# Casting cached keys on GpSimd and turning them in bfloat16

**Trace summary.** The page is one execution under the profiler, slowest core; times in us unless marked ns, Lnnn a source line. Parts: engine busy times, 40 slices in busy tenths (PEclk is TensorE's granted clock), DMA queues, the critical chain, the costliest instruction groups (busy, mean ns, idle before and its releaser), DMA issues.

```text
span 2860.9 us, 41638 instructions; the slowest of 8 cores (2831.1 to 2860.9 us)
## 1 busy us (share of the span) xinstructions
PE 2065.9 (72%) x12721; PEld 1118.7 (39%) x12721; DVE 1708.8 (60%) x2933; ACT 1325.7 (46%) x2683; POOL 451.1 (16%) x855
## 2 busy tenths in 40 slices
PE   4537269999376998955634399979585467799985
PEld 2213124445143444332213144456353266654444
DVE  1885939692434958486884785954524332265955
ACT  2244247573344757425343285754333321166844
POOL 3010002230000313010000031320101022222322
PEclk9758569999586999966757599989585656689997
DMA  9999943899740547473554167656465766656776
GB/s 157 178 126 147 141 60 145 175 209 190 97 118 30 175 160 228 169 181 81 133 113 147 54 207 210 224 205 218 80 183 95 186 251 255 257 190 212 218 216 217
DMA packets 134387, 474.74 MB, mean 166 GB/s; under 512 B 15795, under 2 KB 77533, under 8 KB 102787
## 3 DMA queue, kind: packets, MB, share of 16 engines
q1 hardware_dynamic: 68123, 314.74, 34.5%
q0 software_dynamic: 63024, 151.83, 30.0%
q10 hardware_dynamic: 3024, 5.51, 0.6%
HBM read 501.31 MB, written 156.33 MB: 230 GB/s over the span
## 4 chain that ended last, share of the span: by engine, by line
PE 42%; DVE 20%; DMA 15%; issue 12%; ACT 5%; SPq 4%; DVEq 1%; POOL 1%; ACTq 0%; POOLq 0%
PE ps L1128 15%; PE ps L1751 10%; DMA wslot<-wsc 5%; DVE ffn_P_c0t L1897 4%; DMA od_S_cst<-c 4%; PE ps L1146 4%; DVE ffn_P_act L1906 2%; DMA tile<-xp 2%; PE ps L2204 2%; DVE yT_P L1083 2%; DVE ev_P_cc L1536 2%; PE ps L998 1%; PE ps L2086 1%; DVE hT L1047 1%; PE ps L1286 1%
## 5 line engine op out<-in xcount | busy, mean ns | idle before, releaser
L1128 PE MATMUL ps<-hT,wslot 128*128 128x512 bf16 (+1 forms) x4760 | 919.2, 356 | 88.8 <-DMA wslot<-wsc 38.6
L1128 PEld LDWEIGHTS ps<-hT,wslot 128*128 128x128 bf16 x4760 | 443.5, 102 | 550.6 <-issue 116.6
L1536 DVE SCALAR_TENSOR_TENSOR ev_P_cc<-ev_P_ub,cbp,ev_P_cc 128x512 f32<-128x512 f32 x480 | 326.3, 746 | 0.5
L1860 ACT ACTIVATE ffn_P_c0t<-ps,ffnp 128x512 f32<-128x512 f32 x352 | 277.2, 788 | 90.3 <-DVE ffn_P_act L1906 90.1
L1751 PE MATMUL ps<-ffn_P_act,wslot 128*128 128x512 bf16 x1408 | 317.1, 382 | 0.3
L1900 DVE SCALAR_TENSOR_TENSOR ffn_P_c0t<-ffn_P_up,ffnp,ffn_P_c0t 128x512 f32<-128x512 f32 x352 | 264.4, 751 | 38.0 <-DVE ffn_P_c0t L1897 1.8
L1083 DVE TENSOR_TENSOR yT_P<-yT_P,rstd_post 128x512 f32<-128x512 f32 x128 | 86.8, 689 | 308.1 <-ACT rstd_post L1033 308.1
L1897 DVE SCALAR_TENSOR_TENSOR ffn_P_c0t<-ffn_P_up,ffnp,ffn_P_c0t 128x512 f32<-128x512 f32 x352 | 262.6, 746 | 5.2 <-ACT ffn_P_c0t L1860 4.8
L1857 ACT COPY ffn_P_up<-ps 128x512 f32<-128x512 f32 x352 | 206.5, 587 | 8.7 <-PE ps L1128 8.7
L1751 PEld LDWEIGHTS ps<-ffn_P_act,wslot 128*128 128x128 bf16 x1408 | 138.2, 98 | 168.3 <-issue 7.1
L1708 POOL COPY ffn_P_up<-hal 128x4 f32<-128x4 f32 x176 | 88.2, 501 | 535.1 <-ACT sq L1160 377.3
(11 more groups left out here) (334 smaller groups left out, 2892.3 us busy)
## 6 DMA issues: line engine op xcount, KB each, us to landing
wslot<-wsc SPq DMA_DIRECT2D x205, 1024.0 KB, 7.6
s_kv<-c POOLq DMA_DIRECT2D x128, 510.0 KB, 9.6
od_S_cst<-c SPq DMA_DIRECT2D x16, 2048.0 KB, 9.9
wsc<-w_up POOLq DMA_DIRECT2D x20, 1024.0 KB, 122.5
od_S_cst<-c SPq DMA_DIRECT2D x16, 1024.0 KB, 6.4
s_kv<-c POOLq DMA_DIRECT2D x32, 504.0 KB, 8.8
wslot<-wsc SPq DMA_DIRECT2D x20, 768.0 KB, 8.8
wslot<-wsc SPq DMA_DIRECT2D x25, 512.0 KB, 7.1
```

The source lines that it names most:

```text
L1128: mm = pe.e.matmul(ps[0:M, 0:T], lhsT=w[:, k, col0:col0 + M], rhs=N.hT[:, k, 0:T], start=(k == 0), stop=(k == 7))
L1536: ins = dve.e.scalar_tensor_tensor(out=cc, in0=uj, scalar=N.cbp[:, c, j:j + 1], in1=cc, op0=ALU.mult, op1=ALU.add)
L1860: act.e.activation(out=cd, in_=psv, func=AF.Identity, bias=N.ffnp[:, ch, prow + 3:prow + 4], scale=N.ffnp[:, ch, prow + 2:prow + 3]).then_inc(
```

**Starting point.**

- median of 3 runs: 2906.95 us (2873.33 to 3000.31)
- profiled execution: 2862.53 us, span 2860.9 us
- spans of the 8 cores: 2831.1 to 2860.9 us
- busy: PE, DVE, ACT, POOL: 72%, 60%, 46%, 16%
- chain that ended last: PE 42%, DVE 20%, DMA 15%, issue 12%
- of it, DMA od_S_cst<-c: 4%
- PE, transposes of the cached keys (L2204): 416 of them, 416 ns mean, 94.2 us busy, 42.2 us idle before them, for DMA od_S_cst<-c

**Reference program.**

```python
def dilated_attn(q, kv_full, offset, window, dilation, bias):
    J = window // dilation + 1
    pos = offset + jnp.arange(Lq, dtype=jnp.int32)
    idx = pos[:, None] - dilation * jnp.arange(J, dtype=jnp.int32)[None, :]
    ...
        kv_sel = kv_full[:, ib]
        s = jnp.einsum('bqhd,bqjhd->bqhj', qb, kv_sel[:, :, :, 0]).astype(jnp.float32) + bias_hj[None, None]
        s = jnp.where(vb[None, :, None, :], s, -jnp.inf)
        lse = jax.nn.logsumexp(s, axis=-1)
        p = jnp.exp(s - lse[..., None])
        o = jnp.einsum('bqhj,bqjhd->bqhd', p.astype(qb.dtype), kv_sel[:, :, :, 1])
```

**Change tried.** The values get two buffers, used by turns. A buffer for the keys in bfloat16, `kc`, and an identity in bfloat16 are added; they and the second value buffer lie where the prompt's keys and values lay. GpSimd now casts each part's keys, then its values. TensorE turns `kc` instead of `cst`, with bfloat16 in PSUM, and waits for GpSimd's cast instead of for the load. SyncE's refill of `cst` waits for GpSimd's casts alone.

```diff
-            B.vc, B.kTc = A.buf("od_S_vc", [128, 13, 256], BF16), A.buf("od_S_kTc", [128, 26, 128], BF16)
+            B.vc, B.kTc = [A.buf("od_S_vc0", [128, 13, 256], BF16)], A.buf("od_S_kTc", [128, 26, 128], BF16)
+            K = Arena(nc, keys, mark)
+            B.vc.append(K.buf("od_S_vc1", [128, 13, 256], BF16))
+            B.kc, B.identb = K.buf("od_S_kc", [128, 13, 256], BF16), K.buf("od_S_identb", [128, 128], BF16)
...
             if b:
-                sp.wait_ge(N["pe_odd"], ("ct", b - 1, 8))
                 sp.wait_ge(N["pool_odd"], ("vca", b - 1))
...
             if b:
-                sp.wait_ge(N["pe_odd"], ("ct", b - 1, 22))
                 sp.wait_ge(N["pool_odd"], ("vcb", b - 1))
...
+        wait_border(N, pool, place)
+        pool.e.tensor_copy(out=B.identb[:], in_=N.ident[:]).then_inc(*up("identb"))
         for b in range(16):
             pool.wait_ge(N["ld_ca"], (b, 1))
             if b:
-                pool.wait_ge(N["pe_odd"], ("cpv", b - 1))
-            pool.e.tensor_copy(out=B.vc[:, 0:5, :], in_=B.cst[:, 0:5, 256:512]).then_inc(*up(("vca", b)))
+                pool.wait_ge(N["pe_odd"], ("ct", b - 1, 8))
+            pool.e.tensor_copy(out=B.kc[:, 0:5, :], in_=B.cst[:, 0:5, 0:256]).then_inc(*up(("kca", b)))
+            if b >= 2:
+                pool.wait_ge(N["pe_odd"], ("cpv", b - 2))
+            pool.e.tensor_copy(out=B.vc[b % 2][:, 0:5, :], in_=B.cst[:, 0:5, 256:512]).then_inc(*up(("vca", b)))
             pool.wait_ge(N["ld_cb"], b)
-            pool.e.tensor_copy(out=B.vc[:, 5:13, :], in_=B.cst[:, 5:13, 256:512]).then_inc(*up(("vcb", b)))
+            if b:
+                pool.wait_ge(N["pe_odd"], ("ct", b - 1, 22))
+            pool.e.tensor_copy(out=B.kc[:, 5:13, :], in_=B.cst[:, 5:13, 0:256]).then_inc(*up(("kcb", b)))
+            pool.e.tensor_copy(out=B.vc[b % 2][:, 5:13, :], in_=B.cst[:, 5:13, 256:512]).then_inc(*up(("vcb", b)))
...
+def half_bank(ps):
+
+    return ps[:, 0:256].bitcast(BF16)
...
-            mm = pe.e.transpose(out=ps[:, j * 128:(j + 1) * 128], in_=B.cst[:, tl, hp * 128:(hp + 1) * 128], identity=N.ident[:])
+            mm = pe.e.transpose(out=half_bank(ps)[:, j * 128:(j + 1) * 128], in_=B.kc[:, tl, hp * 128:(hp + 1) * 128], identity=B.identb[:])
...
     for b in range(16):
-        pe.wait_ge(N["ld_ca"], (b, 1))
+        pe.wait_ge(N["pool_odd"], "identb")
+        pe.wait_ge(N["pool_odd"], ("kca", b))
         pe_cache_turn(N, pe, b, CT[:3])
         if b:
             pe_cache_values(N, pe, accs, b - 1)
-        pe.wait_ge(N["ld_cb"], b)
+        pe.wait_ge(N["pool_odd"], ("kcb", b))
         pe_cache_turn(N, pe, b, CT[3:])
```

More of the change, by code:

```diff
@@ L2215, in pe_cache_values @@
         for tl in range(13):
-            pe.e.matmul(num[:, 8 * b:8 * b + 8], lhsT=B.vc[:, tl, h * 64:(h + 1) * 64], rhs=ptv[:, h, 8 * tl:8 * tl + 8],
+            pe.e.matmul(num[:, 8 * b:8 * b + 8], lhsT=B.vc[b % 2][:, tl, h * 64:(h + 1) * 64], rhs=ptv[:, h, 8 * tl:8 * tl + 8],
                         start=False, stop=True, skip_group_check=True)
@@ L2330, in act_cache @@
             act.wait_ge(N["pe_odd"], ("ct", b, j0))
-            act.e.copy(out=B.kTc[:, j0:j0 + n, :], in_=N.bank(("ct", b, j0))[:, 0:n * 128].rearrange("p (j k) -> p j k", k=128)).then_inc(
+            act.e.copy(out=B.kTc[:, j0:j0 + n, :], in_=half_bank(N.bank(("ct", b, j0)))[:, 0:n * 128].rearrange("p (j k) -> p j k", k=128)).then_inc(
                 *N.frees(("ct", b, j0), "act_odd", ("ct", b, j0)))
@@ L2423, in dve_cache @@
             dve.wait_ge(N["pe_odd"], ("ct", b, j0))
-            dve.e.tensor_copy(out=B.kTc[:, j0:j0 + n, :], in_=N.bank(("ct", b, j0))[:, 0:n * 128].rearrange("p (j k) -> p j k", k=128)).then_inc(
+            dve.e.tensor_copy(out=B.kTc[:, j0:j0 + n, :], in_=half_bank(N.bank(("ct", b, j0)))[:, 0:n * 128].rearrange("p (j k) -> p j k", k=128)).then_inc(
                 *N.frees(("ct", b, j0), "dve_odd", ("ct", b, j0)))
```

**After the run.** The changed kernel takes 2855.56 us (median of 6 runs, 2850.16 to 2898.42) against 2870.57 us for the kernel before, run on the same chip (median of 6). The ratio leaves out runs in which one die was granted a lower clock and the time was longer, so it says 11 us where the two medians lie 15 apart. The median of 2906.95 us that was known ahead came from three runs that lay 127 us apart; 25 further runs of the kernel before have a median of 2868.98 us.

What follows compares the result with a forecast made beforehand. The prediction took the cache loop as paced by the large part's refill: a round of 9.3 + 3.8 + 0.4 = 13.5 us against 13.62, about -4 us in all. It forecast 2890 us, 2855 to 2935, without deriving that from the sum.

Steps and rivals of the forecast that it cites:

- loads pace the loop and TensorE's savings stay off the path: Samples' cache loop, about 220 us: TensorE mostly waits for loads, so little of its bfloat16 saving reaches the end.
- the refill costs 3.8 us of casts where 3.4 us of turning stood: Large part's staging buffer: refill waits for two GpSimd casts, 2 x 1.89 us, instead of TensorE; 0.4 us more a sample.
- the small load would queue behind the large one, and the large one land sooner: Cache loop's loads: with the small load's loop open, it queues second; the large load's landing is taken as 9.3 us.
- The sum: Cache loop: 16 x (-0.1) us with a shorter way through the last sample, about -4 us, between -15 and +15.
- 0.4 us of overhead: Last term of the cache loop's round, 9.3 + 3.8 + 0.4 = 13.5 us, between 12.8 and 14.4.
- a shorter way through the last sample: End of the cache loop: counted with 16 x (-0.1) us to reach about -4 us; no size of its own.
- the small load's loop: Smaller part's load: waits for 2.5 us of casts instead of the previous sample's products and 1.25 us; its loop opens.
- there is little room below, as the loop already moves 240 to 290 GB/s: Cache loop: even a round at 290 GB/s saves some 2 us, 35 us in all.
- The level: Whole kernel's time: 2890 us, 2855 to 2935; within 2% 0.93, faster by over 2% 0.03, slower 0.04.
- The way to the other side: GpSimd's casts and VectorE's evictions: large part's casts 5 us or more, round 2 us longer, kernel about 2925 us; slower 0.04.

**Why the prediction was wrong in level and in size, and what of its mechanism held.**

**Main cause.** The kernel became 11 us shorter (ratio 0.9961, 0.9944 to 0.9978) because the values have two buffers, not because the keys are cast by GpSimd or turned in bfloat16. With the second value buffer alone, in the kernel before, the ratio was 0.996 (0.9943 to 0.9976). With everything but that buffer it was 1.0031 (0.9992 to 1.007): casts of the keys and bfloat16 turns (the transposes of the keys on TensorE) by themselves bring nothing. With one buffer the small load of a sample (part a of the staging buffer) waits for a cast of the values, the cast for TensorE's products of the sample before, those for the turn, the turn for the small load before. That ring is 13.6 us in the kernel before. Two buffers open it. What is left is the large load (part b, 2 MB) plus the time that its staging buffer is held, 13.02 us a round against 13.63, mean of 8 cores; 15 rounds of it are 9.2 us, which is how much shorter the loop is.

**That loads pace the loop and TensorE's savings stay off the path: right.** TensorE's turning fell from 94.2 to 49.7 us and its wait rose. With float32 turns put back and the rest of the change kept, the ratio to the kernel before was 0.9971, some 3 us from the changed kernel's 0.9961 and not told from it.

**That the refill costs 3.8 us of casts where 3.4 us of turning stood: right.** The two casts of the large part took 1.89 and 1.85 us, 3.74 us in the chain.

**That the small load would queue behind the large one, and the large one land sooner: right, but its size was missed.** The sum put the landing at 9.3 us and 0.4 us of overhead, a round of 13.5 us. Landing measured 8.95 us (9.7 before) and the overhead about 0.3 us, so a round is 13.0. Half a microsecond a round was missed, the larger part of it in the landing, and over the loop some 7 us: the sum had 16 rounds of -0.1 us, the fifteen measured rounds brought 0.61 us each, 9 us. The rest of the sum's -4 us, a shorter way through the last sample, did not come: from the issue of the last large load to the loop's end it was 20.7 us before and after. The sum compared single rounds read from one core, 13.62 before and a guessed 13.5 after, and the two differ by less than the guess is worth. It also named the small load's loop only in passing and did not give its length, 13.6 us, as long as the one through the large load; opening it is what the change brought.

**That there is little room below, as the loop already moves 240 to 290 GB/s: not borne out.** These are means over stretches in which, for a part of each round, no transfer is in flight. In one round of the kernel before, the core's transfers moved 393 to 479 GB/s in each microsecond from 2390 to 2396 us and nothing from 2385 to 2387 and from 2398 to 2400 us. The changed kernel moved 301 GB/s from 2299 to 2357 us.

**The level: wrong, and this is the step that failed.** The prediction's sum says that the kernel gets 4 us shorter, but nothing leads from there to its 2890 us. From 2906.95 us, the median of three runs that lay 127 us apart, the sum gives 2903 us; from the profiled execution's 2862.53 us it gives 2858.5 us, 3 us from what was measured; 2890 lies between them. Against the 2870.57 us that the kernel before takes, 2890 is 19 us slower where the sum said faster, so the time forecast contradicted the sum. That the true time lay inside the stated range, 2855 to 2935, by half a microsecond is luck.

**The way to the other side, casts and evictions that slow each other: it did not happen.** The cast of 128x2048 took 1.89 us before, and 1893 ns in the mean after, with twice as many of them. VectorE's evictions of float32, 128x512, took 692 ns before and 688 ns with all of GpSimd's casts beside float32 turns.

Why the large load lands sooner is shown in part. With the small load held back until the last cast, so that it goes out 0.8 us ahead of the large one, the round rose to 15.7 us and the kernel to 2899.6 us (one run); that kernel also has no transfer in flight during the casts. The Trainium skill, page "DMA: Bandwidth & Descriptors", section "Queues, rings and completion order", says that each DMA engine consumes its ring's descriptors in ring order. The traces agree: the small load's 1 MB lands in 6.4 us when issued first (before), and in 9.3 us when issued behind the 2 MB (after). What counts for the large load seems to be how much of the small one is still in flight with it. In the three kernels whose small load goes out just ahead, the landing of the large one falls with the head start (medians): 10.8 us at 0.8 us, 9.7 us at 3.0 us, and 8.8 us at 3.7 us, in the changed kernel with one value buffer. That is no later than the 8.95 us with the small load behind, so going out ahead is not in itself what costs. How much of a landing belongs to queueing and how much to the load on the memory as a whole was not told apart.

**What to carry to other kernels.**

When a loop is paced by refills, list every closed ring that leads from a load back to its next issue, with its length; a buffer that breaks the ring through several engines can be worth more than faster work on any of them. Look at when loads reach a shared queue, too: with the small load held back until just before the large one, and nothing in flight during the casts, this kernel took 44 us more than with the small load out while the large one's buffer was held. And take the level of a forecast from the profiled execution where the few times known lie far apart.

**What the runs showed of the hardware.**

VectorE evicts 128x512 from PSUM in 692 ns when it is float32 and in 421 ns when it is bfloat16, both to bfloat16 in SBUF. ScalarE takes 533 ns for either. The Trainium skill, page "VectorE: DVE Perf Modes", section "Why PSUM operands drop a tier", allows an operand in PSUM at most the mode of doubled rate that reads through one port, and one of float32 only the single rate; the 692 and 421 ns agree with it, as the bfloat16 eviction is the faster one, though not by half.

The granted clock of TensorE stayed at 0.50, its level of 1.2 GHz, all through the loop where the turns were in bfloat16. Its mean was 0.62 (before) and 0.59 (float32 turns put back into the changed kernel) between 2320 and 2480 us where they were in float32 and TensorE was busy for 117 us of the 160 instead of 91. In the changed kernel TensorE waited for GpSimd and the loads, and its work is in the chain of the loop in the last sample alone, so the lower clock cost little there. In the 30 us that take in the loop's end and the start of the next stage the granted clock was 0.84 before and 0.81 after; what that costs was not tested.

A core's transfers moved about 430 GB/s while both loads were in flight (426, 393, 426 and 426 in the four microseconds from 2374 us of the changed kernel), against 264 GB/s in the mean from 2320 to 2480 us.
